# Normalising the selected-key attention after its product, with queries on the output's partitions

## The edit

The plain product is turned round: the transposed probabilities become the stationary operand (128x128) and 64 columns of the values the moving one, so that queries stand on the output's partitions. The reciprocals are taken for each unit, VectorE multiplies the product of a block of queries by them from PSUM into `r1`, TensorE transposes `r1`, and ScalarE copies the transposes into the layout of before. The product with the identity goes. The order of ScalarE's last steps in the attention changes, and the mask that marks selected keys is made by two VectorE operations in place of one.

```diff
--- before.py
+++ after.py
@@ -2980,14 +2980,14 @@
         if i < 3:
             IDX_DVE[ps_[-1]].append(("bias", i, 0))
     IDX_REST = [("round", 3, n) for n in range(10, 16)] + [("bias", 3, 0)]
-    REST = [int(s in (0, 2, 4, 6, 8, 10, 16)) for s in range(36)]
+    REST = [int(s in (0, 2, 4, 6, 8, 10, 16)) for s in range(34)]
     UL = [(l, u) for l in range(2) for u in range(32)]
     IG = [(l, g) for l in range(2) for g in range(6)]
     IH = [(l, g, b) for l, g in IG for b in range(4)]
     u_qk = Signal(sem("unit_qk"), UL)
     u_max = Signal(sem("unit_max"), UL)
     u_exp = Signal(sem("unit_exp"), UL)
-    u_nrm = Signal(sem("unit_norm"), [(l, u) for l in range(2) for u in range(16)])
+    u_nrm = Signal(sem("unit_norm"), UL)
     u_tr = Signal(sem("unit_T"), UL)
     u_pt = Signal(sem("unit_PT"), UL)
     u_pv = Signal(sem("unit_pv"), UL)
@@ -3004,7 +3004,7 @@
     lam_e = Signal(sem("lam_exp"), ["set"])
     y_hi = Signal(sem("y_hi"), [(l, k) for l in range(2) for k in YK])
     y_lo = Signal(sem("y_lo"), [(l, k) for l in range(2) for k in YK])
-    q_n = Signal(sem("rows_set"), [(l, k, i) for l in range(2) for k, i in (("r", 0), ("r", 1), ("m", 0), ("r", 2), ("m", 1), ("r", 3), ("m", 2), ("m", 3))])
+    q_n = Signal(sem("rows_set"), [(l, i) for l in range(2) for i in range(4)])
     q_T = Signal(sem("rows_T"), [(l, i) for l in range(2) for i in range(4)])
     q_y = Signal(sem("rows_copy"), [(l, i) for l in range(2) for i in range(4)])
 
@@ -3279,7 +3279,9 @@
             v.wait_ge(*V.val())
             v.match_replace(out=w_, in_to_replace=m8b[:, :], in_values=src, imm_value=-3e38).then_inc(*V.inc())
             return
-        v.tensor_scalar(w_, w_, -2e38, -1e30, ALU.is_ge, ALU.mult).then_inc(*V.inc())
+        v.tensor_scalar(w_, w_, -2e38, -1.0, ALU.is_lt, ALU.add).then_inc(*V.inc())
+        v.wait_ge(*V.val())
+        v.tensor_scalar(w_, w_, 1e30, None, ALU.mult).then_inc(*V.inc())
         v.wait_ge(*V.val())
         v.memset(bi[0:64, i - 1, ns - 64:ns], -1e30).then_inc(*V.inc())
         v.wait_ge(*V.val())
@@ -3374,25 +3376,22 @@
             if diff and u >= 2:
                 pe.wait_ge(*u_out.val((l, u - 2)))
             if not diff and h == 0:
-                pe.wait_ge(*(u_out.val((l, 14 + i)) if i < 2 else q_n.val((l, "m", i - 2))))
+                pe.wait_ge(*(u_out.val((l, 14 + i)) if i < 2 else q_y.val((l, i - 2))))
             if diff:
                 for j in range(i + 1):
                     m = pe.matmul(ps[6 + u % 2][:, 0:128], PTb[:, u % 4, 0, j * 128:(j + 1) * 128], vt[:, j, 512 + 128 * h:640 + 128 * h],
                                   start=(j == 0), stop=(j == i))
             else:
-                for j in range(i + 1):
-                    for c in range(2):
-                        m = pe.matmul(ps[6 + i % 2][64 * c:64 * c + 64, 128 * h:128 * h + 128], vt[:, j, 128 * h + 64 * c:128 * h + 64 * c + 64],
-                                      PTb[:, u % 4, c, j * 128:(j + 1) * 128], start=(j == 0), stop=(j == i))
+                for c in range(2):
+                    for j in range(i + 1):
+                        m = pe.matmul(ps[6 + i % 2][:, 128 * h + 64 * c:128 * h + 64 * c + 64], PTb[:, u % 4, c, j * 128:(j + 1) * 128],
+                                      vt[:, j, 128 * h + 64 * c:128 * h + 64 * c + 64], start=(j == 0), stop=(j == i))
             m.then_inc(*u_pv.inc((l, u)))
 
-        def plain_scale(i):
-            pe.wait_ge(*q_n.val((l, "r", i)))
-            pe.wait_ge(*q_y.val((l, i)))
+        def plain_T(i):
+            pe.wait_ge(*q_n.val((l, i)))
             for h in range(4):
-                for c in range(2):
-                    m = pe.matmul(ps[6 + i % 2][64 * c:64 * c + 64, 128 * h:128 * h + 128],
-                                  rin[:, 4 * i + h, c:c + 1].to_broadcast([128, 64]), ident)
+                m = pe.transpose(ps[6 + i % 2][:, 128 * h:128 * h + 128], r1[:, i % 2, h * 128:(h + 1) * 128], ident)
             m.then_inc(*q_T.inc((l, i)))
 
         for s in range(36):
@@ -3402,15 +3401,15 @@
                 tr(s - 3)
             if s >= 4:
                 pv(s - 4)
-            if s in (26, 30, 34):
-                plain_scale((s - 26) // 4)
+            if s in (25, 29, 33):
+                plain_T((s - 25) // 4)
             for i in {33: (0, 1), 34: (2, 3)}.get(s, ()):
                 pe.wait_ge(*u_max.val((l, 31)))
                 pe.wait_ge(*n_mul.val((l, i)))
                 for h in range(4):
                     m = pe.transpose(ps[i][:, h * 128:(h + 1) * 128], ob[:, i, h * 128:(h + 1) * 128], ident)
                 m.then_inc(*n_T.inc((l, i)))
-        plain_scale(3)
+        plain_T(3)
 
     def attn_act(act, l):
         n0 = first_of[l, "out"]
@@ -3420,7 +3419,7 @@
                 act.wait_ge(*n_T.val((l, i)))
                 act.activation(ym_(l)[:, 4:8, i * 128:(i + 1) * 128], v4(ps[i][:, :]), ACT.Copy, scale=gsc[:, l:l + 1]).then_inc(*n_y.inc((l, i)))
         def plain_y(i):
-            act.wait_ge(*u_pv.val((l, 19 + 4 * i)))
+            act.wait_ge(*q_T.val((l, i)))
             act.activation(ym_(l)[:, 0:4, i * 128:(i + 1) * 128], v4(ps[6 + i % 2][:, :]), ACT.Copy).then_inc(*q_y.inc((l, i)))
         for s in range(36):
             if 2 <= s < 34:
@@ -3441,10 +3440,10 @@
                 for c in range(2):
                     p_ = Pb[:, s % 4, c, 0:128 * (i + 1)]
                     m = act.activation(p_, p_, ACT.Exp, scale=-1.0, bias=stt_[:, s % 4, c:c + 1],
-                                       accum_out=rin[:, s - 16, c:c + 1] if s >= 16 else esum[:, 0, s:s + 1] if c == 0 else stt_[:, s % 4, 5:6])
+                                       accum_out=esum[:, 0, s:s + 1] if UNITS[s][2] and c == 0 else stt_[:, s % 4, 4 + c:5 + c])
                 m.then_inc(*u_exp.inc((l, s)))
-            if s in (24, 28, 32):
-                plain_y((s - 24) // 4)
+            if s in (26, 30, 34):
+                plain_y((s - 26) // 4)
             if s in (17, 18):
 
                 act.wait_ge(*u_qk.val((l, 15)))
@@ -3455,13 +3454,14 @@
             if s == 34:
                 rows_T(0)
         rows_T(2)
-        plain_y(3)
         act.wait_ge(*n_y.val((l, 3)))
         for k in YK:
             if k == 0:
-                act.wait_ge(*q_n.val((l, "m", 3)))
+                act.wait_ge(*q_y.val((l, 3)))
                 split_hi(act, n0 + 2)
             act.activation(hx[0][:, k, :], ym_(l)[:, k, :], ACT.Copy).then_inc(*y_hi.inc((l, k)))
+            if k == 5:
+                plain_y(3)
 
     def attn_dve(v, l):
         v.wait_ge(*w_use.val(first_of[l, "in"] + 26))
@@ -3489,12 +3489,16 @@
             s_ = stt_[:, u % 4, :]
             p0, p1 = (Pb[:, u % 4, c, 0:ns] for c in range(2))
             v.wait_ge(*u_exp.val((l, u)))
-            v.reciprocal(s_[:, 7:8], s_[:, 5:6]).then_inc(*V.inc())
-            v.wait_ge(*V.val())
-            v.scalar_tensor_tensor(out=s_[:, 6:7], in0=esum[:, 0, u:u + 1], scalar=s_[:, 7:8], in1=lms[:, l, 7:8], op0=ALU.mult,
-                                   op1=ALU.mult).then_inc(*V.inc())
-            v.wait_ge(*V.val())
-            v.scalar_tensor_tensor(out=p0, in0=p1, scalar=s_[:, 6:7], in1=p0, op0=ALU.mult, op1=ALU.add).then_inc(*u_nrm.inc((l, u)))
+            if diff:
+
+                v.reciprocal(s_[:, 7:8], s_[:, 5:6]).then_inc(*V.inc())
+                v.wait_ge(*V.val())
+                v.scalar_tensor_tensor(out=s_[:, 6:7], in0=esum[:, 0, u:u + 1], scalar=s_[:, 7:8], in1=lms[:, l, 7:8], op0=ALU.mult,
+                                       op1=ALU.mult).then_inc(*V.inc())
+                v.wait_ge(*V.val())
+                v.scalar_tensor_tensor(out=p0, in0=p1, scalar=s_[:, 6:7], in1=p0, op0=ALU.mult, op1=ALU.add).then_inc(*u_nrm.inc((l, u)))
+            else:
+                v.reciprocal(rin[:, u - 16, :], s_[:, 4:6]).then_inc(*u_nrm.inc((l, u)))
 
         n0 = first_of[l, "out"]
 
@@ -3513,32 +3517,28 @@
                 for k in range(2):
                     v.wait_ge(*V.val())
                     v.tensor_tensor(nrm[:, 0, :], nrm[:, 0, :], esum[:, 1, :], ALU.mult).then_inc(*(n_sum.inc(l) if k else V.inc()))
-        def plain_recip(i):
-
-            rn = rin[:, 4 * i:4 * i + 4, :].rearrange("p h c -> p (h c)")
-            v.wait_ge(*u_exp.val((l, 19 + 4 * i)))
-            v.reciprocal(rn, rn).then_inc(*q_n.inc((l, "r", i)))
-
-        def plain_mul(i):
-            y = ym_(l)[:, 0:4, i * 128:(i + 1) * 128]
-            v.wait_ge(*q_T.val((l, i)))
-            v.tensor_tensor(y, y, v4(ps[6 + i % 2][:, :]), ALU.mult).then_inc(*q_n.inc((l, "m", i)))
+        def plain_norm(i):
+
+            v.wait_ge(*u_pv.val((l, 19 + 4 * i)))
+            v.wait_ge(*u_nrm.val((l, 19 + 4 * i)))
+            if i >= 2:
+                v.wait_ge(*q_T.val((l, i - 2)))
+            v.tensor_tensor(r1[:, i % 2, :].rearrange("p (n q) -> p n q", q=64), ps[6 + i % 2][:, :].rearrange("p (n q) -> p n q", q=64),
```

(13 more changed lines are left out.)

## The computation

```python
def dsa_mixer(q, k, v, iq, ik, iw):
    ...
        score = jnp.einsum('bqhs,bqh->bqs', jax.nn.relu(dots), w)
        score = jnp.where(admissible[None], score, -jnp.inf)
        _, idx = lax.top_k(score, topk)
        ...
        logits = jnp.einsum('bqhd,bqkhd->bhqk', qb, k_sel) * scale
        logits = jnp.where(valid[:, None], logits, -jnp.inf)
        p = jax.nn.softmax(logits, axis=-1)
        return jnp.einsum('bhqk,bqkhd->bqhd', p, v_sel)

def diff_mixer(q, k, v, lam, lam_init, g_subln):
    ...
        attn = p[:, 0] - lam * p[:, 1]
        return jnp.einsum('bhqs,bshe->bqhe', attn, v)
...
        mixed = jnp.concatenate([out_a, out_b], axis=-1)
        x = x + jnp.einsum('bsc,cd->bsd', mixed, w_out[layer])
```

## Baseline

| what | us |
|---|---|
| device time, median of 3 (lowest, highest) | 2959.18 (2955.38, 2962.99) |
| the profiled execution's own time | 2959.18 |
| span of the profiled execution | 2957.4 |
| TensorE matmul busy | 2765.1 (93%) |
| TensorE weight load busy | 2109.2 (71%) |
| VectorE busy | 1738.3 (59%) |
| ScalarE busy | 1130.9 (38%) |

### One profiled run, no edit

One profiled execution on the slowest core, in us unless ns is written; L12 is line 12 of the kernel. 1 busy time (PEld: TensorE's weight loads), 2 busy tenths in 40 slices (PEclk: granted clock), 3 DMA queues, 4 the chain that ended last, 5 costly groups with the idle time before them and its releaser, 6 DMA issues.

```text
span 2957.4 us, 41985 instructions
## 1 busy us (share of the span) xinstructions
PE 2765.1 (93%) x16994; PEld 2109.2 (71%) x16994; DVE 1738.3 (59%) x3144; ACT 1130.9 (38%) x2004; POOL 209.9 (7%) x211
## 2 busy tenths in 40 slices
PE   7999887878999999999988998999999998999998
PEld 4888764776566766766654775788888775788887
DVE  4256866666677777767656688433333588433333
ACT  3332223223145565555641337432223336532222
POOL 0000000000012222212210030000000020000000
PEclk9999887989999999999999999999999999999999
DMA  6210001322449888999977250222323241222412
GB/s 230 86 57 22 1 1 45 102 80 87 168 161 353 342 340 343 355 356 353 352 280 304 93 132 19 86 93 84 123 68 117 93 128 22 86 79 73 141 55 74
DMA packets 186543, 442.39 MB, mean 150 GB/s; under 512 B 21284, under 2 KB 110695, under 8 KB 167015
## 3 DMA queue, kind: packets, MB, share of 16 engines
q1 hardware_dynamic: 161862, 396.59, 37.2%
q0 software_dynamic: 24480, 43.04, 4.9%
HBM read 426.43 MB, written 38.29 MB: 157 GB/s over the span
## 4 chain that ended last, share of the span: by engine, by line
PE 69%; DVE 7%; DMA 5%; ACT 3%; issue 2%; POOL 0%; SPq 0%; POOLq 0%; ACTq 0%; DVEq 0%
PE ps L296 16%; PE ps L298 16%; PE ps L297 15%; PE ps L2496 6%; PE ps L2012 2%; DMA ring<-in_ew 2%; PE ps L1504 2%; PE ps L2522 2%; DMA hg<-h_rows,idx 1%; PE ps L2735 1%; PE ps L2216 1%; DVE Pb L3482 1%; DMA yr<-y_rows 1%; PE ps L3368 1%; PE ps L1537 1%
## 5 line engine op out<-in xcount | busy, mean ns | idle before, releaser
L2947 DVE TENSOR_TENSOR wf<-ring,wf 128x1024 fp32r<-128x1024 f32 (+1 forms) x152 | 181.7, 1196 | 314.0 <-ACT wf L2943 313.7
L2943 ACT ACTIVATE wf<-ring 128x1024 fp32r<-128x1024 f32 (+1 forms) x152 | 156.8, 1033 | 349.6 <-PE ps L298 349.6
L296 PE MATMUL ps<-hxh,wf 128*128 128x512 f32 (+1 forms) x736 | 279.9, 380 | 2.3 <-DVE hxl L3110 2.3
L297 PE MATMUL ps<-hxl,wf 128*128 128x512 f32 (+1 forms) x736 | 279.5, 380 | 0.0
L298 PE MATMUL ps<-hxh,wf 128*128 128x512 f32 (+1 forms) x736 | 279.5, 380 | 0.0
L2434 DVE TENSOR_TENSOR spA<-ring,spA 128x1024 fp32r<-128x1024 f32 x156 | 184.8, 1222 | 107.5 <-ACT spA L2429 107.0
L2496 PE MATMUL ps<-ring,hdT 128*128 128x512 f32 x520 | 234.8, 594 | 0.8 <-issue 0.8
L2429 ACT ACTIVATE spA<-ring 128x1024 fp32r<-128x1024 f32 x156 | 158.4, 1054 | 61.7 <-DMA ring<-in_ew 51.8
L2496 PEld LDWEIGHTS ps<-ring,hdT 128*128 128x128 f32 x520 | 93.8, 190 | 94.3 <-issue 90.2
L2434 DVE TENSOR_TENSOR spB<-ring,spB 128x1024 fp32r<-128x1024 f32 x104 | 124.1, 1221 | 62.6 <-ACT spB L2429 62.5
L296 PEld LDWEIGHTS ps<-hxh,wf 128*128 128x128 f32 x736 | 138.4, 188 | 29.0 <-DVE hxl L3110 2.7
(11 more groups left out here) (617 smaller groups left out, 6144.8 us busy)
## 6 DMA issues: line engine op xcount, KB each, us to landing
ring<-in_ew SPq DMA_DIRECT2D x65, 2048.0 KB, 12.1
ring<-in_ew SPq DMA_DIRECT2D x65, 1024.0 KB
ring<-in_w_in SPq DMA_DIRECT2D x17, 2048.0 KB, 7.9
ring<-in_w_gate SPq DMA_DIRECT2D x20, 1024.0 KB, 5.5
ring<-in_w_up SPq DMA_DIRECT2D x20, 1024.0 KB, 8.1
ring<-in_w_down SPq DMA_DIRECT2D x16, 1024.0 KB, 5.0
adaw<-in_ada_w SPq DMA_DIRECT2D x24, 512.0 KB, 6.3
ring<-in_w_out SPq DMA_DIRECT2D x6, 2048.0 KB, 8.5
```

The source lines that it names most:

```text
L296: pe.matmul(o, lhs[0], rhs[0], start=start, stop=False)
L297: pe.matmul(o, lhs[0], rhs[1], start=False, stop=False)
L2943: act.activation(item_part(n)[0], item_raw(n), ACT.Copy).then_inc(*w_hi.inc(n))
L2947: v.tensor_tensor(item_part(n)[1], item_raw(n), f(item_part(n)[0]), ALU.subtract).then_inc(*w_lo.inc(n))
```

## Timing with the edit

Change in run time: +0.61%.

| | us |
|---|---|
| before, median of 8 (lowest, highest) | 2959.6 (2955.38, 2972.59) |
| after, median of 8 (lowest, highest) | 2977.81 (2970.17, 2990.06) |
| after / before, 95% interval | 1.0061 (1.0045 to 1.0078) |
| profiled execution after: its own time, its span | 2973.56, 2971.8 |

What follows compares the result with a forecast made beforehand. TensorE was taken to set the pace in the selected-key units. Per layer 8.9 - 1.1 - 1.6 - 2.0 - 0.6 + 0.3 = 3.9 us, 7.8 for two, gave 2967 us, range 2958 to 2974.

Steps and rivals of the forecast that it cites:

- the edge of no change: Whole kernel: 3.9 us a layer slower, 7.8 us for two, 0.26%; chances faster 0.08, same 0.50, slower 0.42.
- Where the change acts: Second half of each layer's attention, 16 units of selected-key heads: TensorE sets the pace, busy 7.29 of 7.30 us.
- The price of the products: Probabilities-values products in selected-key units: each eight cost about 0.89 us more, 80 a layer, +8.9 us a layer.
- Transposes in place of the scale product: Inside the attention stretch: four transposes replace sixteen scale records of 0.87 us, saving 0.36 us three times, -1.1 a layer.
- The end: Between last product and output projection: scale product and the 2.03 us TensorE wait are shortened, 1.6 us less a layer.
- TensorE's waits shrinking: Selected-key units: the 1.8 us of waits for ScalarE are mostly filled, about -2 us a layer with small ones around.
- the copy that now gates the next products: ScalarE's copy in the attention, together with the added VectorE mask operation, adds about 0.3 us a layer.
- strongest way to a clear slowdown: Selected-key units: nothing of the longer products is hidden and the clock gives nothing back; 6.5 us a layer, 2972 us.
- The clock: Behind the gap ahead of the output projection, granted clock 0.64: a shorter gap may give some back, -0.6 us a layer.

## Afterwards

### Why the prediction was wrong

The prediction was 2967 us in a range of 2958 to 2974, "the edge of no change"; measured were 2977.81 against 2959.6 us. The direction in its sum, a few us to the slow side, was right, and the size was less than half.

**The main cause.** The slowdown comes mainly from two things, and the prediction put the first of them at next to nothing. TensorE waits 3.1 us in each layer for ScalarE copies that read the transposed result of a block of queries and free its PSUM bank for the products of a later block. Each was issued behind two exponentials, and the first of a layer behind two table loads as well. With these copies issued one step earlier the kernel took 2966.64 us, ratio to before 1.0029 (1.0019 to 1.0038): about 11 of the 18 us went. The second cause are the products of the probabilities with the values, which no longer run two heads side by side. With these alone put back to the old form the kernel took 2969.01 us, so about 9 of the 18 us went. Which of the two is the larger is not shown: the intervals overlap, and the gains do not add up. With both taken away it took 2962.96 us, ratio 1.0007 (0.9995 to 1.0020). That is not told apart from the kernel before.

In layer 0, from the attention's first logit product to the output projection's first product, the sum closes so: 82.16 us before; 84.02 with the change but the old products and the early copy (+1.86); 85.56 with the new products as well (+1.54); 88.42 with the late copy, the whole change (+2.86). The shares depend on the order in which the parts are added. Added alone to the kernel before, the new products cost 4.61 us a layer.

**Where the change acts.** The prediction said that TensorE sets the pace there. That held: with the products alone changed, most of their added time appeared in the stretch.

**The price of the products.** The prediction gave eight products of the new form (sixteen records on TensorE) about 1.9 us, so 8.9 us a layer, of which 2.0 would fill waits. Measured in a stream were 1.73 us, against 1.02 before. By the chain of waits of the kernel with only the products changed, those of a unit over one to four key blocks grew by 0.02, 0.25, 0.48 and 0.71 us, 5.8 us a layer. The term was mis-sized, because two kinds of reading were compared. The 1.9 us ran from the first start to the last end of sixteen such records elsewhere in the program; the new products of this layer read 1.90 us in that way too, but come every 1.73 us, since they overlap with their neighbours. The 1.02 us for the old form was already such a pace. In the kernel with only the products changed the stretch grew by 4.6 us. TensorE's waits for ScalarE's copies of the probabilities fell from 1.8 to 0.6 us there, so 1.2 us were filled where the prediction had 2.0. In the Trainium skill, "TensorE: Matmul & The Clock Gate", section "LDWEIGHTS (loading the stationary operand)", a load takes a time that goes with its columns, and from its formula I estimate 107 ns for 128. The pace here, 1.73 us / 16 = 108 ns a record, agrees; that the load is what sets it is not shown by a run. The Trainium skill's "TensorEngine Tiling (Array Packing)", section "Theoretical Speedup", gives up to twofold for a dimension of 64 or less; here giving up the pair cost a factor of 1.73 / 1.02 = 1.7.

**The gains.** Transposes in place of the scale product, which spread the reciprocals over the partitions: 0.36 us each were expected, 0.87 - 0.44 = 0.43 came. The end: from the end of the last product to the output projection it was 3.88 us and is 2.01, 1.9 less where 1.6 was expected. Both were right to within 0.3 us a layer.

**The step that failed.** The prediction counted on TensorE's waits shrinking by 2.0 us a layer, and put the copy that now gates the next products, together with the added mask operation, at 0.3 us. In layer 0 these waits, those at the end left out, grew instead from 2.0 to 5.3 us. The waits for the copy are 3.1 us of that, and issuing it earlier gave 2.86 us of the stretch back where the clock stayed up. I had placed the copy by its step in the pipeline and not by its place in ScalarE's queue. There the first one of a layer stood behind two table loads of 1.28 us each and two exponentials, while the block that it reads had been ready for 8 us.

Nor had I counted the wait of the transposes for VectorE's first multiply, 0.9 us a layer. That wait was gone when the reciprocals were taken four units at a time, as before, in place of unit by unit, where VectorE waits for ScalarE's exponentials each time. TensorE then reached the products that wait for the copy 1.4 us sooner in each layer. This is probably a part of the 1.9 us that remain with the products and the copy put right; reciprocals, products and copy were not put right together.

The prediction also named 6.5 us a layer as its strongest way to a clear slowdown, near the 6.3 and 8.0 us measured. That nearness is luck: that way had the longer products at 8.9 us with nothing of them hidden.

**The clock.** The prediction hoped for 0.6 us a layer from a higher granted clock behind a shorter gap ahead of the output projection. In layer 0 it came to nothing: 0.66 after, 0.64 before. In layer 1 the output projection began at full clock, but the clock had fallen to half earlier, behind the 2.3 us in which TensorE waited for the copy, and the stretch there was 1.7 us longer than in layer 0. Over all traced kernels with the shorter gap the clock behind it stayed up in 5 of 10 layers; with the old gap it fell in 4 of 4.

**What stays open.** The traced execution took 2973.56 us, and the median is 4 us above it. Its slower fellows, up to 2990 us, were not traced. That more falls of the clock make them slow is likely, and what speaks for it is the mean granted clock of each execution: of the 19 on record of the kernel after, the five fastest have 0.963 to 0.965 and the five slowest 0.959 to 0.962. In which stretch it fell is not shown. The spread by itself says little, as the eight executions of the kernel before lay within 17 us of each other too.

### What to carry to other kernels

When a change makes one engine's result free a buffer for another, look at what stands ahead of the freeing instruction in its own queue, table loads included; its own duration says little (here 0.57 us, for a wait of 2.25). Eight fp32 products took 1.7 times as long with full 128-column weights and 64 moving columns as with 64-column weights two side by side, so turning the operands round to save a small scaling must win that back. A price for a run of instructions should be read between the starts of its neighbours in a full stream, and not from its first load to its last end.

### What was not expected of the hardware

A pause of TensorE of 2.3 us in the middle of the selected-key units was followed by a granted clock of 0.50 (1.2 in place of 2.4 GHz), for 3 to 10 us, in 4 of the 6 traced layers that had it: one of two with the change, one of two with the old products put back, two of two with the reciprocals batched. In the 8 traced layers without that pause (before, the products alone, the copy earlier, and both put right) the clock did not fall there. Measured against the run with the copy issued earlier, the same wait thus cost 2.9 us in one layer and 4.5 in another of the same execution.
